# The prologue's latent products by chunk pairs, modulation rows turned at once, key/value norm sums between the query halves

## What was changed

The blocks' weight chunks are issued behind the 13th to 16th early load of a block (before: behind the 10th to 13th); in the first block all four are issued behind its last early load. ScalarE and VectorE make all eight tiles of a block ahead of its third and fourth chunk, and split the next block's first two chunks before its rows are copied out (only in the first block the second chunk stands among the tiles). On TensorE `turn` follows its block's last early pair at once, a block's products go first for output tiles 0 and 1 over all four input tiles and then for 2 and 3, and the last block runs keys, keys, queries, key sums, queries. The squares of the key/value latents get a buffer of their own, `kv_sq`, in place of `acc0`.

```diff
--- before.py
+++ after.py
@@ -165,6 +165,7 @@
         cos, sin, rot = rope_s[:, 0:SEQ], rope_s[:, SEQ:2 * SEQ], rope_s[:, 2 * SEQ:2 * SEQ + P]
         pairing = rope_s[:, 2 * SEQ + P:]
         early_rows = at("early_rows", [P, 2, 512], f32, phase_at)
+        kv_sq = at("kv_sq", [P, LT, NTOK], f32, phase_at)
         early = [at("early0", [P, RING, CH], f32, ada_at), at("early1", [P, RING, CH], f32, phase_at + 4096)]
         silu_z = at("silu_z", [P, KT, 32], f32, sqt_at)
         hc_hi = at("hc_hi", [P, KT, SEQ], f32r, heads_at)
@@ -352,12 +353,12 @@
             for a in range(EARLY_RING, N_EARLY):
                 sp.wait_ge(early_used, a - EARLY_RING + 1)
                 load_early(a)
-                g, i = a // KT, a % KT - 9
-                if 0 <= i < 4:
-                    if g:
-                        follow_split(4 * g + i - RING, i)
-                    else:
-                        load_chunk(i, i)
+                g, i = a // KT, a % KT - 12
+                if g and i >= 0:
+                    follow_split(4 * g + i - RING, i)
+                elif i == 3:
+                    for c in range(RING):
+                        load_chunk(c, c)
             follow_split(C_KR - RING, 0)
             follow_split(C_KR - RING + 1, 1)
             sp.wait_ge(early_used, N_EARLY)
@@ -544,21 +545,20 @@
                 for r in range(4):
                     piece_squares(n, r)
             std(1, NTOK)
+            rows(0)
+            split(0, 0)
             for g in range(QUARTERS):
-                rows(g)
-                if g < QUARTERS - 1:
-                    split(4 * g, 4 * g)
-                    split(4 * g + 1, 4 * g + 1)
                 first_ready(g)
-                for j in range(4):
+                for j in range(2 * QK):
                     first_hi(g, j)
-                if g == QUARTERS - 1:
-                    split(4 * g, 4 * g)
-                    split(4 * g + 1, 4 * g + 1)
+                    if g == 0 and j == 1:
+                        split(1, 1)
                 split(4 * g + 2, 4 * g + 2)
                 split(4 * g + 3, 4 * g + 3)
-                for j in range(4, 2 * QK):
-                    first_hi(g, j)
+                if g < QUARTERS - 1:
+                    split(4 * g + 4, 4 * g + 4)
+                    split(4 * g + 5, 4 * g + 5)
+                    rows(g + 1)
 
             def cq_square(t):
 
@@ -567,7 +567,7 @@
 
             for t in range(LT):
                 act.wait_ge(lat_done, t + 1)
-                act.activation(acc0[:, t * NTOK:(t + 1) * NTOK], bank[t][:, :], ACT.Square).then_inc(lat_sq, 1)
+                act.activation(kv_sq[:, t, :], bank[t][:, :], ACT.Square).then_inc(lat_sq, 1)
             split(C_KR, C_KR)
             split(C_KR + 1, C_KR + 1)
             for t in range(LT):
@@ -976,20 +976,18 @@
                 for j in range(2 * QK):
                     normalised(g, j)
             dve.wait_ge(small_in, 16 * 4)
+            split(0, 0)
             for g in range(QUARTERS):
                 first_mods(g)
-                if g < QUARTERS - 1:
-                    split(4 * g, 0)
-                    split(4 * g + 1, 1)
-                for j in range(4):
+                for j in range(2 * QK):
                     first_lo(g, j)
-                if g == QUARTERS - 1:
-                    split(4 * g, 0)
-                    split(4 * g + 1, 1)
+                    if g == 0 and j == 1:
+                        split(1, 1)
                 split(4 * g + 2, 2)
                 split(4 * g + 3, 3)
-                for j in range(4, 2 * QK):
-                    first_lo(g, j)
+                if g < QUARTERS - 1:
+                    split(4 * g + 4, 0)
+                    split(4 * g + 5, 1)
             split(C_KR, C_KR % RING)
             split(C_KR + 1, (C_KR + 1) % RING)
             dve.wait_ge(norm_summed, NRM_KV + 1)
@@ -1508,11 +1506,10 @@
                 return product(cq_bank(t), slot, u, h_hi[:, k, :], h_lo[:, k, :], k == 0 and t % 2 == 0,
                                k == KT - 1 and t % 2 == 1)
 
-            def latent_unit(g, u):
-
-                kk, half = u // 2, u % 2
-                if u < 2:
-                    pe.wait_ge(lo_done, 4 * g + 2 * u + 2)
+            def latent_unit(g, half, kk):
+
+                if kk == 0:
+                    pe.wait_ge(lo_done, 4 * g + 2 * half + 2)
                 if half == 0:
                     pe.wait_ge(h_ready, 2 * (QK * g + kk + 1))
                 for t in (2 * half, 2 * half + 1):
@@ -1522,24 +1519,26 @@
                 if kk == QK - 1:
                     mm.then_inc(chunk_used, 2)
 
-            def latent_last():
+            def last_keys(half):
 
                 g = QUARTERS - 1
+                pe.wait_ge(lo_done, 4 * g + 2 * half + 1)
                 for kk in range(QK):
-                    pe.wait_ge(h_ready, 2 * (QK * g + kk + 1))
-                    for t in range(LT):
-                        if kk == 0 and t % 2 == 0:
-                            pe.wait_ge(lo_done, 4 * g + 1 + t)
+                    if half == 0:
+                        pe.wait_ge(h_ready, 2 * (QK * g + kk + 1))
+                    for t in (2 * half, 2 * half + 1):
                         mm = latent_kv(g, t, kk)
                         if kk == QK - 1:
                             mm.then_inc(lat_done, 1)
-                for t in range(LT):
-                    if t % 2 == 0:
-                        pe.wait_ge(lo_done, 4 * g + 2 + t)
+
+            def last_queries(half):
+
+                g = QUARTERS - 1
+                pe.wait_ge(lo_done, 4 * g + 2 * half + 2)
+                for t in (2 * half, 2 * half + 1):
                     for kk in range(QK):
                         mm = latent_cq(g, t, kk)
-                    if t % 2:
-                        mm.then_inc(chunk_used, 2)
+                mm.then_inc(chunk_used, 2)
 
             def rope_keys(c, half, u0=0, u1=8):
 
@@ -1558,22 +1557,42 @@
             pe.wait_ge(silu_ready, 1)
             for i in range(8):
                 first_sums(i // 4, i % 4)
-            for a in range(0, N_EARLY, 2):
-                g, k = a // KT, a % KT
-                early_pair(a)
-                if g and k == 2:
-                    turn(g - 1)
-                if g and 6 <= k < 14:
-                    units = {6: (0,), 8: (1, 2), 10: (3, 4), 12: (5,)}[k]
-                    if g < QUARTERS - 1 and k == 12:
-                        units = (5, 6, 7)
-                    for u in units:
-                        latent_unit(g - 1, u)
-            turn(QUARTERS - 1)
-            latent_unit(QUARTERS - 2, 6)
-            latent_unit(QUARTERS - 2, 7)
-            latent_last()
-            lat_sum(acc0[:, :].rearrange("p (t n) -> p t n", t=LT), NTOK, LT)
+            def early_pairs(g, *pairs):
+
+                for i in pairs:
+                    early_pair(KT * g + 2 * i)
+
+            early_pairs(0, *range(8))
+            turn(0)
+            for kk in range(QK):
+                early_pairs(1, kk)
+                latent_unit(0, 0, kk)
+            for kk in range(QK):
+                early_pairs(1, QK + kk)
+                latent_unit(0, 1, kk)
+            turn(1)
+            for g in (2, 3):
+                early_pairs(g, 0, 1)
+                if g == 3:
+                    latent_unit(g - 2, 1, 2)
+                    latent_unit(g - 2, 1, 3)
+                early_pairs(g, 2, 3)
+                latent_unit(g - 1, 0, 0)
+                latent_unit(g - 1, 0, 1)
+                early_pairs(g, 4, 5)
+                latent_unit(g - 1, 0, 2)
+                latent_unit(g - 1, 0, 3)
+                latent_unit(g - 1, 1, 0)
+                early_pairs(g, 6, 7)
+                latent_unit(g - 1, 1, 1)
+                turn(g)
+            latent_unit(QUARTERS - 2, 1, 2)
+            latent_unit(QUARTERS - 2, 1, 3)
+            last_keys(0)
+            last_keys(1)
+            last_queries(0)
+            lat_sum(kv_sq, NTOK, LT)
+            last_queries(1)
             rope_keys(C_KR, 0, 0, 2)
             pe.wait_ge(var_done, 2)
             lat_sum(cq_sq, SEQ, 2 * LT)
```

## What the kernel has to compute

```python
# D_MODEL 2048, SEQ 256, CTX_LEN 256, Q_LORA 512, KV_LORA 512, QK_ROPE 64
sh1, sc1, g1, sh2, sc2, g2 = _ada(c, ada_w[i], ada_b[i])         # silu(c) @ w + b
hx = _modulate(_rmsnorm(x, norm1_g[i]), sh1, sc1)                # h * (1 + scale) + shift
csh1, csc1, ... = _ada(c_ctx, ada_w[i], ada_b[i])
hc = _modulate(_rmsnorm(ctx, norm1_g[i]), csh1, csc1)
def _mla_down(h, w_dqkv):
    d = h @ w_dqkv                                               # 2048 -> 512 + 512 + 64
    return d[..., :Q_LORA], d[..., Q_LORA:Q_LORA + KV_LORA], d[..., Q_LORA + KV_LORA:]
def _mla_queries(c_q, g_q, w_uq):
    q = (_rmsnorm(c_q, g_q) @ w_uq)...
def _mla_keys(c_kv, g_kv, w_ukv):
    kv = (_rmsnorm(c_kv, g_kv) @ w_ukv)...
```

## Where the time went without the edit

| | before |
|---|---|
| device time, median of 3 runs (lowest to highest) | 2122.95 us (2110.27 to 2126.66) |
| profiled execution, first to last instruction | 2138.7 us (no other time is on record for it) |
| PE busy | 2071.3 us, 97% |
| PEld (weight loads) busy | 1995.6 us, 93% |
| DVE busy | 1608.4 us, 75% |
| ACT busy | 1044.1 us, 49% |
| mean granted TensorE clock | 0.990 |
| HBM read | 544.16 MB |

### Its profile

How to read it: one execution, slowest core, us unless ns; L and a number is a source line. 1 busy time by engine, 2 the same in 40 slices (tenths; PEclk the granted TensorE clock), 3 DMA queues, 4 the chain that set the end, 5 groups by cost and what they waited for, 6 DMA issues and landing times.

```text
span 2138.7 us, 44829 instructions
## 1 busy us (share of the span) xinstructions
PE 2071.3 (97%) x17120; PEld 1995.6 (93%) x17120; DVE 1608.4 (75%) x1892; ACT 1044.1 (49%) x1489; POOL 81.8 (4%) x63
## 2 busy tenths in 40 slices
PE   6989999999999999999999999999999999999997
PEld 3678888899999999999999989999999999999997
DVE  3238989898888888988888868998886664456665
ACT  2355666545555555433455543465555553335553
POOL 0000000031000000000000211200000000000012
PEclk8999999999999999999999999999999999999999
DMA  9954666796888788899888836968865555555663
GB/s 374 364 218 161 234 219 235 264 379 232 291 293 291 278 291 286 326 371 373 314 293 290 293 110 252 356 217 287 282 233 181 186 185 190 194 194 189 195 189 128
DMA packets 127805, 547.37 MB, mean 256 GB/s; under 512 B 14576, under 2 KB 15088, under 8 KB 107120
## 3 DMA queue, kind: packets, MB, share of 16 engines
q1 hardware_dynamic: 127728, 546.31, 71.9%
HBM read 544.16 MB, written 2.10 MB: 255 GB/s over the span
## 4 chain that ended last, share of the span: by engine, by line
PE 85%; DVE 10%; ACT 2%; DMA 2%; issue 1%; SPq 0%; DVEq 0%; ACTq 0%
PE bank L1397 27%; PE bank L1398 26%; PE bank L1399 26%; DVE acc L878 3%; DVE w_lo L855 2%; DMA early<-early_w 1%; PE bank L1489 1%; PE bank L1476 1%; DVE pt_lo L859 1%; DVE negmax L1054 1%; PE bank L1403 1%; ACT prob L629 1%; PE bank L1405 1%; PE bank L1404 1%; DVE v_lo L859 0%
## 5 line engine op out<-in xcount | busy, mean ns | idle before, releaser
L496 ACT CAST w_hi<-raw 128x1024 fp32r<-128x1024 f32 x642 | 671.9, 1049 | 523.0 <-PE bank L1399 414.9
L855 DVE TENSOR_TENSOR w_lo<-raw,w_hi 128x1024 fp32r<-128x1024 f32 x642 | 787.6, 1239 | 182.8 <-ACT w_hi L496 182.5
L1397 PE MATMUL bank<-h_hi,w_hi 128*128 128x256 f32 x3216 | 899.5, 280 | 3.1 <-DVE h_lo L1182 3.1
L1398 PE MATMUL bank<-h_lo,w_hi 128*128 128x256 f32 x3216 | 898.5, 279 | 0.0
L1399 PE MATMUL bank<-h_hi,w_lo 128*128 128x256 f32 x3216 | 898.4, 279 | 0.0
L1397 PEld LDWEIGHTS bank<-h_hi,w_hi 128*128 128x128 f32 x3216 | 608.7, 189 | 6.1 <-issue 3.7
L1399 PEld LDWEIGHTS bank<-h_hi,w_lo 128*128 128x128 f32 x3216 | 608.4, 189 | 0.0
L1398 PEld LDWEIGHTS bank<-h_lo,w_hi 128*128 128x128 f32 x3216 | 604.3, 188 | 0.0
L1397 PE MATMUL bank<-a_hi,w_hi 128*128 128x256 f32 x1408 | 391.8, 278 | 2.1 <-DVE a_lo L859 2.0
L1399 PE MATMUL bank<-a_hi,w_lo 128*128 128x256 f32 x1408 | 391.2, 278 | 0.0
L1398 PE MATMUL bank<-a_lo,w_hi 128*128 128x256 f32 x1408 | 391.2, 278 | 0.0
(11 more groups left out here) (195 smaller groups left out, 2049.6 us busy)
## 6 DMA issues: line engine op xcount, KB each, us to landing
raw<-weights SPq DMA_DIRECT2D x642, 512.0 KB, 4.8
ada<-ada_late SPq DMA_DIRECT2D x160, 1024.0 KB, 5.1
early<-early_w SPq DMA_DIRECT2D x64, 512.0 KB, 7.9
ctx_s<-ctxT SPq DMA_DIRECT2D x4, 512.0 KB, 5.7
x<-xT SPq DMA_DIRECT2D x4, 512.0 KB, 8.5
outT<-h_pre SPq DMA_DIRECT2D x4, 512.0 KB, 2.6
dft_s<-dft SPq DMA_DIRECT2D x1, 1040.0 KB, 8.3
conv_s<-conv SPq DMA_DIRECT2D x2, 176.0 KB, 5.8
```

The lines of the kernel that those rows point to most:

```text
L496: act.copy(w_hi[:, slot, :], raw[:, slot, :]).then_inc(hi_done, 1)
L855: dve.tensor_tensor(w_lo[:, slot, :], raw[:, slot, :], w_hi[:, slot, :].bitcast(f32), ALU.subtract)\
L1397: pe.matmul(out, wh, hi_part, start=first, stop=False)
L1398: pe.matmul(out, wh, lo_part, start=False, stop=False)
```

## Forecast, written ahead of the run

The prologue was taken as bound by DMA until the early modulation weights arrive, and by handshakes between row blocks. Savings of 7.5 + 4 + 1 = 12.5 us from 2122.95 gave 2110 us, range 2100 to 2122.

## Timing with the edit

About level: a run takes 0.47% less time than it did.

| | before | after |
|---|---|---|
| device time, median of 20 runs each (lowest to highest) | 2123.59 us (2110.27 to 2132.49) | 2114.53 us (2096.94 to 2134.75) |
| ratio after to before, 95% interval | | 0.9953 (0.9930 to 0.9975) |
| profiled execution, first to last instruction | 2138.7 us | 2095.1 us |
| shifts of the fourth row block (first `mod_c` of the block, DVE) | 134.84 us | 125.96 us |
| first row maximum of the head loop (first `negmax`, DVE) | 195.70 us | 184.80 us |

The changed kernel is faster by 0.25 to 0.70%, that is 5 to 15 us of 2123.59; the medians differ by 9.06 us. The ratio leaves out one slow execution of the changed kernel (2134.75 us).

What follows compares the result with a forecast made beforehand.

Steps and rivals of the forecast that it cites:

- the first term: Early loads in the prologue: closing about 5 us of DMA gaps and starting latent products sooner saves 7 to 8 us.
- the second: Last row block: splitting two chunks before the turn lets half the keys start near 139 us, saving about 4 us.
- the third: Key sums ahead of query products: VectorE's normalisation starts about 3 us sooner, worth at most 1 or 2 us.
- The way to be slower that was named: Eight activation pairs delay third and fourth chunk splits by about 4 us per block; three boundaries wait, giving 2130 us.

## Looking back

### Why the prediction was right, and which of its terms were not

The forecast was 2110 us, 0.6% faster, with 2100 to 2122 us as its range; measured were 2114.53 us and 0.47% (0.25 to 0.70%). In the traces the gain is 10.9 us when the head loop begins with its first row maximum (184.80 in place of 195.70 us), and it passes through the heads nearly whole (11.1 us at 403 us, 10.6 us at 482 us). Its direction and size were right. Two of its terms held in size and one had the wrong sign. That the sum of 12.5 us came so near 10.9 us is in part luck: the first term was 1.4 us too small, the second 0.5 us and the third 2.5 us too large.

**The main cause: the first row block's modulation rows are turned to columns some 9 us sooner, and the prologue keeps that lead.** The shifts that VectorE makes from them come at 43.26 us in place of 52.12 us, the first latent product at 48.0 us in place of 56.4 us. From there to the shifts of block 4 the two kernels take nearly the same time, 77.9 us after and 78.5 us before the change. (That the lead is 8.9 us at the shifts of block 1 and again at those of block 4 is chance: two more kernels with the same order there had the first ones at 41.82 and 42.73 us.) With only this first turn put back behind two early pairs of the next block (products with four more chunks of the modulation matrix), the first latent product was at 56.5 us, the fourth shifts at 133.40 us in place of 125.96 us, and the total was that of the kernel before (ratio 1.0003, 0.9971 to 1.0034). So this one turn carries 7.4 us of the lead; with the turns of blocks 1 to 3 all put back the fourth shifts came at 135.41 us, and nothing of the lead was left. The turn comes sooner by two parts that work only together. The four weight chunks (2 MB, about 5 us at the 409 GB/s measured from 30 to 50 us) must not stand among the block's early loads (put back there, they held the first turn's shifts to 48.99 us, 5.7 us later), and the turn must not wait for two pairs of the next block, whose loads then stand behind those chunks. The new order of loads alone put the fourth shifts at 137.73 us, 2.9 us later than before; all the rest without it put them at 134.55 us, against 134.84 us before.

**Early loads, put at 7 to 8 us by closing about 5 us of DMA gaps and by an early start: 8.9 us.** Both parts were named, and the gaps closed by about what was forecast: from 40 to 120 us the DMA share rose from 0.95 to 1.02, which is 5.6 us of DMA time. The new order of the loads does not close them by itself: taken alone it made them larger (0.90 in that stretch; 0.63 from 70 to 80 us, where the kernel before had 0.79 and the changed one has 1.03). A load waits for a buffer that an engine frees, and with the new order alone SyncE waited 30.5 us between 60 and 110 us for TensorE to free an early buffer, so the DMA fills only when the work starts sooner too. The other kernels whose first latent product comes late lose DMA time as well: the share was 0.94 with the loads put back, 0.93 with the first turn late and 0.92 with three turns late. Against the changed kernel that is 6 to 10 us of DMA time, the kernel before and the loads alone included, and the fourth shifts of these five come 7.4 to 11.8 us later. This compares traces; no run held the DMA full with a late start.

On TensorE's side the same lead shows as less idle time: between the first latent product and the fourth shifts it idled 7.2 us before (busy 71.16 of 78.40 us) and 3.0 us after (74.99 of 78.00), and that is the room in which three more early pairs of 1.0 us each, not yet done at the earlier start, find their place. From 60 to 120 us the changed kernel's DMA moved 407 GB/s at a share of 1.02. The Trainium skill, "DMA: Bandwidth & Descriptors", section "Where 436 GB/s comes from", puts the ceiling of the ports at 435 GB/s, and the trace lies 6% under it; the same section has transfers between HBM and SBUF bound at about 358 GB/s, and these loads, with one core at work, ran above that, so here the measurement decides.

**The last block, put at 4 us: 3.5 us.** Before, TensorE waited 2.6 us for the low parts of the block's chunks and then ran at a granted clock of 0.50 (144 to 146 us), which is the 1.2 GHz level. From the kernel before, the first matmul behind the wait (its idle time in brackets) and the stretch at the lower clock (start and end, length, busy time of PE, PEld, DVE, ACT and POOL, granted clock, DMA share, GB/s):

```profile
141.70 0.36 PE L1397 MATMUL bank<-hc_hi,w_hi 128*128 128x256 f32 x1 [2.55 <-DVE w_lo L855]
144.00:146.00 2.00, 2.00 (x10) 2.00 (x11) 1.64 (x3) 2.00 (x5) 0.00 (x0) 0.50 0.72 221
```

After, with the chunks split before the turn, the granted clock is 1.00 in every 2 us stretch from 128 to 144 us. The lead grows from 8.9 us at the fourth shifts to 11.9 us when the last query products and the key sums are both done. With the last block and the sums put back it was 60.89 us from the fourth shifts to the first row maximum, with the sums alone put back 57.38 us; the difference of 3.5 us is the order of the last block, and kernels with the same order in this stretch agree within 0.4 us. In the first of these runs matmuls stood 0.21 us apart from 1.2 us behind the wait on, in place of 0.12 us. The Trainium skill, "TensorE: Matmul & The Clock Gate", section "What's actually happening", says that the throttled clock is the default and activity releases it. By that rule the wait costs again after it has ended, and the trace of that run agrees: fourteen matmuls at the lower level between 134.4 and 137.7 us, some 0.09 us more each, 1.3 us.

**The key sums ahead of the last queries, put at a gain of at most 1 or 2 us, 1 us in the sum: a loss of 1.5 us.** This step failed. It held that sums that are ready 3 us sooner let the normalisation start sooner. They were ready at 148.9 us, 2.4 us sooner against the fourth shifts than with the sums behind the queries, but ScalarE takes the key norm's square root only behind the squares of the last queries and the cast of a chunk, and VectorE takes the reciprocal only behind that chunk's low part. The last queries now end 3.4 us later, since the sums stand in front of them, and so everything behind them starts later. With the sums moved back behind both halves, the reciprocal and the first row maximum came 1.46 us sooner; 0.5 us of that was left at 403 us. The forecast had TensorE's work set the end here; in the changed kernel it is the chain over ScalarE and VectorE, and TensorE waits 0.9 us for VectorE's copy of the rotary keys, a wait that neither the kernel before nor the one with the sums moved back has. The terms give 8.9 + 3.5 - 1.5 = 10.9 us, the whole lead at the first row maximum. Whether taking the square root ahead of the last queries' squares would turn the loss into a gain was not tried.

**The way to be slower that was named did not occur.** It was that eight tiles in a row would delay the third and fourth chunk and stall TensorE at three boundaries. From 50 to 135 us TensorE waits for no low part of a chunk, and 0.3 us for one of a tile.

### What to carry to other kernels

A stage that is paced by DMA and then by TensorE is shortened by bringing forward the first piece of work that only needs what has already landed; look for what stands ahead of it in both orders, that of the loads and that of the engine, since moving it in one alone brought at most 0.3 us here up to the fourth block. A sum that is moved forward is worth something only if the engine that reads it takes it up there; follow the reader's own program order before counting the gain. When a total varies by more than the effect, read an early point of the trace that repeats within 0.4 us, and keep the total for the verdict.

### What the hardware showed that was not expected

TensorE has two paces at the same granted clock. In the last FFN, where the code is the same and TensorE is busy without a gap, the profiled kernel before did 851 matmuls in 100 us and the changed one 885, 117.5 and 113.0 ns each, both at a granted clock of 1.00. The stretch from 1450 to 1550 us, of the kernel before and then of the changed one:

```profile
1450.00:1550.00 100.00, 100.00 (x851) 100.00 (x851) 83.58 (x98) 52.44 (x72) 0.00 (x0) 1.00 0.80 281
```

```profile
1450.00:1550.00 100.00, 100.00 (x885) 100.00 (x884) 86.47 (x103) 54.65 (x74) 0.00 (x0) 1.00 0.81 282
```

The pace is not a matter of the change: the kernel with the new order of loads alone, the slowest of all in its prologue, ran at the faster pace in both FFNs like the changed one, the changed kernel with the old last block ran 885 per 100 us in the first FFN and 852 in the second, and the one with three turns put back ran the reverse (851 from 600 to 800 us, then 885). Of the eight traces six show both paces, and all six switch from the slower to the faster one within a stage: the kernel before did 852 matmuls from 1600 to 1700 us and 885 from 1800 to 1900 us. This is where the other 33 us of the profiled pair come from: the stretches from 492 to 1190 us and from 1382 to 2067 us were 19.4 and 13.7 us longer before. Over the eight traces the same two stretches together took 1349.8 to 1383.7 us, so the pace is large enough to put runs of one kernel 20 us and more apart; that it does is not shown, since no kernel was profiled twice. What sets the pace stays open. The Trainium skill, "TensorE: Matmul & The Clock Gate", section "What's actually happening", tells of two states of the clock, half and full; these two paces, 4% apart, are both within the full one by the profile.
